# Expert weights of a two-layer mixture model loaded and released in halves of 1 MB

**Profile.** One profiled execution on the slowest core, in us unless ns is written; L12 is line 12 of the kernel. 1 busy time (PEld: TensorE's weight loads), 2 busy tenths in 40 slices (PEclk: granted clock), 3 DMA queues, 4 the chain that ended last, 5 costly groups with the idle time before them and its releaser, 6 DMA issues.

```text
span 804.7 us, 8401 instructions
## 1 busy us (share of the span) xinstructions
PE 738.4 (92%) x3226; PEld 368.3 (46%) x3226; DVE 222.3 (28%) x733; ACT 138.7 (17%) x383; POOL 39.3 (5%) x50
## 2 busy tenths in 40 slices
PE   7999995999999988988999999995999999988985
PEld 4447543533333332334988866543533333332331
DVE  0248435211011110104011489436211011110104
ACT  0228400210010100000002178401210010100000
POOL 0100000000000000001300043000000000000000
PEclk9999995999999999999999999997999999999998
DMA  8992147089999999999925230047079999999981
GB/s 331 411 367 88 38 186 299 1 336 428 429 424 428 428 428 427 429 366 391 355 110 209 68 141 2 14 196 314 0 324 430 427 426 428 430 428 427 426 364 67
DMA packets 26600, 237.80 MB, mean 295 GB/s; under 512 B 2256, under 2 KB 4608, under 8 KB 13888
## 3 DMA queue, kind: packets, MB, share of 16 engines
q1 hardware_dynamic: 25344, 232.86, 70.4%
q0 software_dynamic: 1216, 4.38, 1.4%
HBM read 236.18 MB, written 1.05 MB: 295 GB/s over the span
## 4 chain that ended last, share of the span: by engine, by line
PE 72%; DMA 16%; DVE 8%; issue 3%; ACT 1%; ACTq 0%; DVEq 0%; SPq 0%
PE bank L810 32%; DMA weight_slots<-in_moe_w 15%; PE bank L739 7%; PE bank L993 5%; PE bank L821 5%; PE bank L794 4%; PE bank L933 4%; PE bank L901 2%; PE bank L1013 2%; DVE work L1321 2%; DVE work L1700 2%; PE bank L1032 1%; PE bank L1044 1%; PE bank L1080 1%; DVE x_tok L1353 1%
## 5 line engine op out<-in xcount | busy, mean ns | idle before, releaser
L810 PE MATMUL bank<-weight_slots,work 128*64 128x512 f32 x1056 | 300.7, 604 | 10.2 <-DMA weight_slots<-in_moe_w 7.8
L810 PE MATMUL bank<-work 128*64 128x512 f32 x480 | 172.5, 602 | 11.6 <-DMA weight_slots<-in_moe_w 10.4
L810 PEld LDWEIGHTS bank<-weight_slots,work 128*64 128x64 f32 x1056 | 97.4, 139 | 159.0 <-issue 159.0
L1151 ACT ACTIVATE work<-bank 128x512 f32<-128x512 f32 (+3 forms) x108 | 50.3, 486 | 316.8 <-PE bank L848 164.0
L810 PEld LDWEIGHTS bank<-work 128*64 128x64 f32 x480 | 52.6, 138 | 86.6 <-issue 85.0
L1509 DVE TENSOR_TENSOR work<-work,bank 128x512 f32<-128x512 f32 x16 | 11.0, 688 | 236.8 <-PE bank L810 236.8
L821 PE MATMUL bank<-work 128*128 128x512 f32 x128 | 61.5, 606 | 0.0
L739 PE MATMUL bank<-weight_slots,work 128*128 128x512 f32 x128 | 57.2, 597 | 0.0
L993 PE MATMUL bank<-xT,weight_slots 128*128 128x256 f32 x192 | 43.6, 389 | 0.0
L1519 DVE COPY work<-bank 128x512 f32<-128x512 f32 x16 | 11.1, 692 | 111.0 <-PE bank L810 111.0
L993 PEld LDWEIGHTS bank<-xT,weight_slots 128*128 128x128 f32 x192 | 37.5, 196 | 5.3
(11 more groups left out here) (168 smaller groups left out, 620.2 us busy)
## 6 DMA issues: line engine op xcount, KB each, us to landing
weight_slots<-in_moe_w SPq DMA_DIRECT2D x66, 2048.0 KB, 22.8
work<-in_moe_w SPq DMA_DIRECT2D x30, 2048.0 KB, 23.8
weight_slots<-in_nsa_w_in SPq DMA_DIRECT2D x4, 2048.0 KB, 16.4
weight_slots<-in_mla_w_o SPq DMA_DIRECT2D x2, 2048.0 KB, 31.7
weight_slots<-in_nsa_w_o SPq DMA_DIRECT2D x2, 2048.0 KB, 8.0
weight_slots<-in_mla_w_kvb SPq DMA_DIRECT2D x1, 2048.0 KB, 20.3
work<-in_ln POOLq DMA_DIRECT2D x4, 512.0 KB, 10.8
work<-in_ln SPq DMA_DIRECT2D x4, 512.0 KB, 4.5
```

Source lines behind the costliest of these rows:

```text
L810: ins = pe.matmul(out[CAP * x:CAP * (x + 1), :], src[:, k, CAP * x:CAP * (x + 1)], ws[x][:, k, cols], start=(k == 0), stop=(k == chunks - 1))
L1151: return act.activation(out, in_, ACT.Copy)
```

**Starting point.**

| | us |
|---|---|
| median of three runs | 807.41 |
| the profiled execution's own time | 806.55 |
| its span in the profile | 804.7 |
| TensorE busy | 738.4 (92%) |
| expert matmuls with a matrix from a slot (L810, two groups) | 300.7 and 172.5 |
| HBM read | 236.18 MB, 295 GB/s over the span |
| share of the chain that ended last: L810 | 32% |
| the same: DMA of expert weights | 15% |

**Task.**

```python
for i in range(DEPTH):                       # 2 layers, 256 tokens, D = 1024, FF = 512, float32
    x = layer_norm(DN_ALPHA * x + mixer_i(x), ln1_g[i], ln1_b[i])
    y = hier_moe(x, ...)
    x = layer_norm(DN_ALPHA * x + y, ln2_g[i], ln2_b[i])

def hier_moe(x, wg, bg, we, be, w1, w3, w2):
    ...                                      # gate: the best group, two of its four experts
    for e in range(MOE_EXPERTS):             # 16
        hid = jax.nn.silu(xt @ w1[e]) * (xt @ w3[e])
        y = y + gate[:, e:e + 1] * (hid @ w2[e])
```

**Patch.** The load of every expert matrix becomes two loads of 1 MB with a semaphore each. Of w1 and w3 the halves are the first and the last four of the eight row chunks, so that a partition reads 8 KB in one piece. Of w2 they are the halves of the output columns: a partition reads four pieces of 2 KB. For a pair the first halves of both matrices are issued, then the second halves. A first half waits for the use of the half that lay there: a semaphore raised in the middle of `h1` or `h3`, or `w2_0`. A second half waits as the whole did. TensorE waits for each half where it begins with it.

```diff
@@ the sync engine's loads of the experts
+                def half_free(name):
+                    before = slots.freed_by.get(name)
+                    if before:
+                        kind, *where = before.split(".")
+                        if kind in half_used:
+                            sp.wait_ge(half_used[kind], PAIRS * int(where[0]) + int(where[1]) + 1)
+                        elif kind == "w2_1":
+                            filled(sp, f"w2_0.{where[0]}.{where[1]}")
+                        else:
+                            filled(sp, before)
+
+                def half_tile(w, what, s, h, idx):
+                    tile = slot_view(s, SLOT // 2, 1, off=h * SLOT // 2)
+                    if what == "w2":
+                        return tile.rearrange("p o (c n) -> p (o c) n", c=KF), w[idx, h]
+                    return tile, w[idx, h].unsqueeze(1)
...
-                            load(name, slot_view(s), at_expert(w, e0 + 2 * p + x))
+                            half_free(name)
+                            out, in_ = half_tile(w, what, s, 0, e0 + 2 * p + x)
+                            sp.dma_start(out, in_).then_inc(slot_loaded[s], 16)
+                        for x, name in enumerate(names):
+                            s = slots.at[name][0]
+                            free(name)
+                            out, in_ = half_tile(w, what, s, 1, e0 + 2 * p + x)
+                            sp.dma_start(out, in_).then_inc(second_half_loaded[s], 16)
...
@@ TensorE
+                def two_up(out, names, half_done):
                     for name in names:
                         loaded(pe, name)
+                    ws = [view(name, FF, KD) for name in names]
+                    for k in range(KD):
+                        if k == KD // 2:
+                            for name in names:
+                                second_loaded(pe, name)
                         for x in range(2):
+                            ins = pe.matmul(out[CAP * x:CAP * (x + 1), :], xe[:, k, CAP * x:CAP * (x + 1)],
+                                            ws[x][:, k, :], start=(k == 0), stop=(k == KD - 1))
+                        if k == KD // 2 - 1:
+                            ins.then_inc(half_done, 1)
+                    return ins
+
+                def two_down(out, names, half):
+                    for name in names:
+                        (loaded, second_loaded)[half](pe, name)
+                    ws = [view(name, NB, KF, off=half * SLOT // 2) for name in names]
+                    for c in range(KF):
+                        for x in range(2):
+                            ins = pe.matmul(out[CAP * x:CAP * (x + 1), :], hidT[:, c, CAP * x:CAP * (x + 1)], ws[x][:, c, :],
+                                            start=(c == 0), stop=(c == KF - 1))
+                    return ins
```

More of the change, by code:

```diff
@@ L220, in __init__ @@
         self.count = [0] * (OWN + EXTRA)
-        self.at, self.freed_by, last = {}, {}, {}
+        self.halves = [0] * (OWN + EXTRA)
+        self.at, self.freed_by, self.half_freed_by, self.second_at = {}, {}, {}, {}
+        last = {}
         def put(name, s, done):
@@ L239, in mixture @@
                     for x in range(2):
-                        put(f"{w}.{l}.{p}.{x}", next(ring), f"{done}.{l}.{p}")
+                        name, s = f"{w}.{l}.{p}.{x}", next(ring)
+                        put(name, s, f"{done}.{l}.{p}")
+                        self.halves[s] += 1
+                        self.second_at[name] = (s, self.halves[s])
         straight("mla_", MLA_SLOTS)
@@ L428, in build @@
         slot_loaded = [sem(f"slot{s}_loaded") for s in range(OWN + EXTRA)]
+        second_half_loaded = [sem(f"slot{s}_second_half_loaded") for s in range(OWN + EXTRA)]
+        half_used = {k: sem(f"{k}_first_half_used") for k in ("h1", "h3")}
         x_loaded, const_loaded = sem("x_loaded"), sem("const_loaded")
@@ L502, in loaded, with second_loaded @@
             eng.wait_ge(slot_loaded[s], 16 * k)
+        def second_loaded(eng, name):
+            s, k = slots.second_at[name]
+            eng.wait_ge(second_half_loaded[s], 16 * k)
         block = ctx.enter_context(nc.Block())
@@ L512, in build @@
         w2 = a["moe_w2"].rearrange("e (p c) n -> e p (c n)", c=KF)
+        w1_h = a["moe_w1"].rearrange("e (p h k) n -> e h p (k n)", h=2, k=KD // 2)
+        w3_h = a["moe_w3"].rearrange("e (p h k) n -> e h p (k n)", h=2, k=KD // 2)
+        w2_h = a["moe_w2"].rearrange("e (p c) (h n) -> e h p c n", c=KF, h=2)
         def slot_view(s, cols=SLOT, chunks=1, off=0):
@@ L595, in experts @@
                 seen = set()
+                def half_free(name):
[13 more added lines that the diff above has]
+                    return tile, w[idx, h].unsqueeze(1)
                 for p in range(PAIRS):
-                    for w, what in ((w1, "w1"), (w3, "w3"), (w2, "w2")):
-                        for x in range(2):
-                            name = f"{what}.{l}.{p}.{x}"
+                    for w, what in ((w1_h, "w1"), (w3_h, "w3"), (w2_h, "w2")):
+                        names = [f"{what}.{l}.{p}.{x}" for x in range(2)]
+                        for x, name in enumerate(names):
                             s = slots.at[name][0]
@@ L801, in experts @@
                 alpha_x(l, 1, (0,))
-                def two_experts(out, src, names, chunks, cols_all, cols):
+                def two_up(out, names, half_done):
                     for name in names:
                         loaded(pe, name)
-                    ws = [view(name, cols_all, chunks) for name in names]
-                    for k in range(chunks):
-                        for x in range(2):
-                            ins = pe.matmul(out[CAP * x:CAP * (x + 1), :], src[:, k, CAP * x:CAP * (x + 1)],
-                                            ws[x][:, k, cols], start=(k == 0), stop=(k == chunks - 1))
+                    ws = [view(name, FF, KD) for name in names]
[3 more added lines that the diff above has]
+                                second_loaded(pe, name)
+                        for x in range(2):
+                            ins = pe.matmul(out[CAP * x:CAP * (x + 1), :], xe[:, k, CAP * x:CAP * (x + 1)],
[11 more added lines that the diff above has]
+                                            start=(c == 0), stop=(c == KF - 1))
                     return ins
@@ L832, in experts @@
                         pe.wait_ge(xe_ready[x], PAIRS * l + p + 1)
-                    fill(two_experts(bk(h1), xe, [f"w1.{l}.{p}.{x}" for x in range(2)], KD, FF, slice(0, FF)), h1)
+                    fill(two_up(bk(h1), [f"w1.{l}.{p}.{x}" for x in range(2)], half_used["h1"]), h1)
                     may_fill(pe, h3)
-                    fill(two_experts(bk(h3), xe, [f"w3.{l}.{p}.{x}" for x in range(2)], KD, FF, slice(0, FF)), h3)
+                    fill(two_up(bk(h3), [f"w3.{l}.{p}.{x}" for x in range(2)], half_used["h3"]), h3)
                     if p:
@@ L854, in experts @@
                         may_fill(pe, nm)
-                        fill(two_experts(bk(nm), hidT, [f"w2.{l}.{p}.{x}" for x in range(2)], KF, D, slice(c * NB, (c + 1) * NB)), nm)
+                        fill(two_down(bk(nm), [f"w2.{l}.{p}.{x}" for x in range(2)], c), nm)
                 for half in range(2):
```

**Forecast.** The DMA stream was taken as the limit in each mixture. Per layer, 6.3 us gained against 6.0 to 7.8 us lost gave about 0 to 4 us more in all: 809 us predicted, range 801 to 814 us.

**Effect.** The kernel now needs 0.91% more time.

The kernel takes 814.64 us with the change, against 807.26 us before: a ratio of 1.0091 (95% interval 1.0074 to 1.0109). It is 7.4 us slower. A ratio counts fast executions alone and can differ by some 0.3% from the quotient of the medians that are printed: one execution each of the kernel with 2 KB pieces of w2 alone and of the one with 8 KB pieces of w1 and w3 alone took 4,319 us, which the median counts and the ratio does not.

What follows compares the result with a forecast made beforehand.

Steps and rivals of the forecast that it cites:

- 2 KB pieces of w2: In the mixtures' load stream: 5.4 us instead of 4.9 us per matrix, 6.0 us longer over twelve w2 per layer.
- 8 KB pieces of w1 and w3: In the mixtures' load stream: estimated 1.4% more time for some 26 matrices, up to 1.8 us per layer.
- The direction: Whole kernel: slower, chance 0.45; against faster 0.30 and within 0.2% 0.25.
- the mechanism in the experts: In each mixture: earlier start and shorter last h3 save 6.3 us; smaller pieces cost 6.0 to 7.8 us.
- strongest way to the other side: In w2's loads: 2 KB pieces move at the full 427 GB/s, 6.3 us per layer stay gained, 795 us.
- The earlier start of the stream: At each layer's first h1: loads restart 3.5 us earlier, less 2.45 us for half a matrix left unloaded, 1.05 us net.
- Half of the last w3 product (`h3`): At each layer's end: after the last w3 only 3.5 us of h3 remain instead of 8.78 us, 5.3 us gained.
- The fear that the shorter `h3` would run at a lower clock: After the last w3: the halved h3 may run partly at a lower clock, as 8.78 us against 7.10 us suggests.
- a layer changes by -0.3 to +1.5 us: Per layer: 6.0 to 7.8 us of cost against 6.3 us of gain, or a little more; whole kernel about 0 to 4 us.

**Why the prediction was wrong.**

The forecast was 809 us, slower with a range of 801 to 814 us; measured were 814.64 us. The direction, which had been given a chance of 0.45, and the mechanism in the experts held; the size did not, and a part of the loss lies where the forecast had no term.

**The main cause.** The kernel is slower because its expert weights arrive more slowly in smaller pieces, by some 8 us per layer, of which the finer waits win back only 5 to 6 us. The expert weights are a stream that never pauses, and in smaller pieces it moves less: 428 GB/s before, 409 GB/s with the change over 180 to 340 us, with the DMA engines busy throughout. So the last w3 of a layer lands 7.9 and 7.3 us later, counted from the first expert product (200.2 and 199.5 us instead of 192.25 and 192.2). With w2 alone in pieces of 2 KB and all waits as before, the kernel was 1.4% slower than the kernel before; with the change's order of loads and its waits, but w2 cut by rows, in pieces of 8 KB, it took 800.75 us, 0.6% less than before. This kernel and the change, alike in the number of loads and the fineness of the waits (w2's products are taken in another order), differ by 13 GB/s in the rate of the stream (408 GB/s with the change, 421 with w2 by rows, from 200 to 260 us) and by 1.5% in the ratio to the kernel before.

**2 KB pieces of w2, forecast at 6.0 us per layer from the 388 GB/s of the NSA loads.** Right: alone they cost 6.25 and 6.0 us, and they ran at some 386 GB/s in the changed kernel. The forecast's strongest way to the other side, 795 us, had these pieces at the full rate. The Trainium skill's page "DMA: Bandwidth & Descriptors", section "Specifications", has 512 B as the least transfer for line rate, and by that, pieces of 2 KB would be free. This case disagrees: 386 GB/s in pieces of 2 KB against 427 in pieces of 16 KB. The same page of the Trainium skill, section "Why small descriptors are slow (HBM only)", names a fixed overhead of each packet, and the direction of this trace agrees with it.

**8 KB pieces of w1 and w3, estimated at up to 1.8 us per layer.** About right: alone, with twice the loads, they cost 1.75 and 2.2 us (25 such matrices lie ahead of the last w3, not 26). The forecast took this as the upper end of a range from zero, where it should have been a term of the sum. The pieces together cost about 8.1 us per layer, not 6.0 to 7.8.

**The earlier start of the stream, 3.5 us less 2.45 us for the half matrix more that is left unloaded, 1.05 us net.** Too much in layer 1, about right in layer 2. The first load is issued 3.68 us after the first expert product instead of 7.12 us, 3.4 us earlier. With the early release alone taken out, the last w3 landed 2.9 and 3.4 us later than with it. What is left for the half matrix is 2.9 and 2.5 us, a remainder that was not measured by itself. Net that is 0.0 and 0.9 us.

**Half of the last w3 product (`h3`) instead of a whole one after the last w3, 5.3 us per layer.** Right: 3.65 us instead of 8.78, a gain of 5.1 us, with w2's products following 4.33 us behind as before. The fear that the shorter `h3` would run at a lower clock was unfounded: it took 3.65 us in both layers, with a granted clock of 1.00 (2.4 GHz) from 340 to 360 us. Before, the granted clock there was 0.91.

**The step that failed first: "a layer changes by -0.3 to +1.5 us".** From the first expert product to the end of the last w2 product, layer 1 went from 212.5 to 215.3 us and layer 2 from 212.5 to 214.7 us: +2.8 and +2.2 us. The cost came out just above its range (8.1 us, not 6.0 to 7.8) and the gains below theirs (5.1 to 6.0 us, not 6.3). Each miss is below 1.3 us, but the forecast was a small difference of large terms, and it inherits all their errors, twice over in two layers.

**The second: nothing was allowed for outside the experts.** In the profile the span grew by 8.2 us, of which the two mixtures are 5.0 us. The rest is 3.2 us, and 2.6 us of this lie between 545.4 and 579.5 us before (548.8 and 585.6 after), where TensorE routes and gathers the tokens of layer 2. The instructions are the same; the granted clock is not. Windows of the kernel before (columns: from and to, length, busy us of TensorE, its weight loads, VectorE, ScalarE and GpSimd, granted clock, share of the DMA engines, GB/s), and its gather in the chain that ended last:

```profile
557.00:562.00 5.00, 2.49 (x10) 2.21 (x10) 2.56 (x9) 0.47 (x3) 0.00 (x0) 0.50 0.57 242
562.00:567.00 5.00, 5.00 (x9) 2.64 (x9) 2.87 (x16) 0.00 (x0) 0.00 (x0) 0.71 0.01 3
567.00:572.00 5.00, 5.00 (x13) 3.61 (x13) 1.38 (x2) 1.20 (x2) 0.00 (x0) 1.00 0.00 0
561.64 15.65 PE bank L794 x32
```

and of the changed kernel:

```profile
560.50:566.20 5.70, 2.94 (x12) 2.28 (x12) 2.35 (x10) 0.47 (x3) 0.00 (x0) 0.50 0.12 50
566.20:571.20 5.00, 4.94 (x6) 2.23 (x7) 3.28 (x18) 0.00 (x0) 0.00 (x0) 0.50 0.00 0
571.20:576.20 5.00, 5.00 (x11) 3.16 (x10) 0.69 (x1) 1.15 (x2) 0.00 (x0) 0.88 0.00 0
566.26 17.09 PE bank L835 x32
```

Both gathers (from 561.64 and 566.26 us) begin at the low level (0.50, 1.2 GHz), behind a stretch in which TensorE is about half idle. Before, the level rises within the first five microseconds of the gather (mean 0.71); after, not before the second five (0.50, then 0.88), and the gather takes 17.09 us instead of 15.65. The other 1.2 us lie in the routing just ahead of it (17.4 us instead of 16.3).

Whether this is a price of the halves stays open; the runs point both ways. With the early release taken out, and the same instructions of TensorE, layer 2's gather took 15.74 us. Over all kernels it took 15.6 to 15.7 us in the five without the early release, and 17.0 to 17.1 us in the three with it. But the gather of layer 1, which runs before any expert, took 15.6 to 17.1 us too, and 17.06 us in the kernel before with w2 alone in pieces of 2 KB, where nothing is released early. And executions of one kernel can differ by more than that: with w2 cut by rows, five took 799.5 to 801.3 us at a mean granted clock of 0.976, and three 803.75 to 804.34 us at 0.970 to 0.973. So a longer gather needs no early release; whether the early release brings it on in layer 2 is not shown.

**What to carry to other kernels.**

Where a stream of loads is the limit, cut it along the dimension that keeps each partition's piece long: the same halves with w2 by rows (8 KB) made the kernel 0.6% faster, by columns (2 KB) 0.9% slower. Sum a rate's loss over all bytes that pass ahead of the wait that ends last, here some 37 matrices, and set against it the part of the work behind that wait, which is won only once per layer. Split the next load behind the last wait too, or the wait moves there: with w1 and w3 in halves and w2 whole it moved from w3 to w2 and took back 1.85 of 5.1 us per layer, and the kernel was as fast as before (ratio 0.9999).

**What the runs showed of the hardware.**

- One number fits the rates at the three sizes of piece. A DMA engine's share is a sixteenth: 614 ns for a piece of 16 KB at 427 GB/s, and 676 ns for eight of 2 KB at 388 GB/s, so each further piece costs (676 - 614) / 7, about 9 ns, an estimate from these two rates. By that estimate two pieces of 8 KB take 623 ns, or 421 GB/s, and the kernel with all its expert weights in pieces of 8 KB moved 421 GB/s. Ahead of the last w3 the change adds 12 x 896 pieces for w2 and 25.5 x 128 for w1 and w3 (37 matrices, and the half that was left unloaded), about 876 per engine: 7.8 us by that estimate, and the two runs of the pieces alone summed to 8.0 and 8.2 us.
- At pieces of 2 KB the size of the load made no difference that shows: 388 GB/s in loads of 2 MB (the NSA weights), some 386 GB/s in loads of 1 MB (w2 in halves of its columns).
- Loads to 64 contiguous partitions, one half behind the other, moved 213 GB/s against 427 for loads to all 128, in packets of the same size; the profile showed the DMA engines busy all the same. The Trainium skill's page "SBUF — State Buffer", section "Door 1: The DMA port swizzle (why `[64,N]` ≈ `[32,N]`)", says that a transfer's rate follows from how many of SBUF's 16 ports its partitions reach, and by its table partitions 0 to 63 reach eight; the half rate here agrees with that, though no run here tried another choice of 64 partitions.
